# A fused attention and mixture-of-experts layer: projection copy-outs, head turnings and query parts placed at the next tile

## The edit

The copy-outs of nearly all kinds of projection tile, gate tiles too, are now held until the next tile in the lists of ScalarE and VectorE whenever attention steps stand between (`copies_later`); the second step of the latent queries (`NL`) is held with them. Head turnings, but for the last pair of the first and of the third mixer, and the query parts now stand ahead of the next tile. One more tile stands between the compressed scores (`CS`) and their turning (`CT`), taken from the tiles after the last attention unit. Weight parts are split ahead of the forget gate's step, and the first output tile takes row blocks 2 and 3 first, so that it waits for the two projection banks only at its third and fourth block.

```diff
--- before.py
+++ after.py
@@ -59,6 +59,7 @@
 FIRST_M = 1
 TR_LAG, PV_LAG = 2, 4
 BR_CHUNKS = (3, 2, 3)
+LATE_KINDS = ("fq", "fk", "fv", "nq", "cc", "ss", "sw", "mq", "mk", "mv", "g")
 
 SMALL_GATES = 7
 
@@ -136,7 +137,7 @@
     n_first_tiles = 7
     n_units, n_fox = len(units), FOX_H * NB
 
-    after_tile, after_unit = [], []
+    after_tile, before_tile = [], []
 
     def split_to(end):
         nonlocal split
@@ -147,6 +148,7 @@
     def tile(p):
 
         nonlocal tiles
+        flush(before_tile)
         split_to(tiles + NSPLIT)
         tiles += 1
         kind = pieces[p]["kind"]
@@ -162,6 +164,8 @@
             seq.extend(("RT", i) for i in range(NB))
         if kind == "o" and pieces[p]["j"] == 7:
             seq.append(("XR", 0))
+        if after_tile and after_tile[0][0] == "SM":
+            split_to(tiles + NSPLIT)
         flush(after_tile)
         if kind in ("fv", "mv", "ss", "sw"):
             after_tile.append(("VT", p))
@@ -178,11 +182,10 @@
 
     def finish(u):
         seq.append(("PV", u))
-        flush(after_unit)
         kind, h, i = units[u]
         if h % 2 == 1 and i == NB - 1 and kind in "fwm":
-            late = kind == "f" or (kind == "m" and h == MOBA_H - 1)
-            (after_tile if late else after_unit).append(("OT", ("fwm".index(kind), h // 2)))
+            late = (kind, h) in (("f", FOX_H - 1), ("m", MOBA_H - 1))
+            (after_tile if late else before_tile).append(("OT", ("fwm".index(kind), h // 2)))
 
     def unit(u, first):
 
@@ -211,7 +213,7 @@
     for u in range(n_fox):
         unit(u, 0)
         if u % NB == 0 and 1 <= u // NB < FOX_H - 1:
-            seq.append(("QS", u // NB + 1))
+            before_tile.append(("QS", u // NB + 1))
         if u % 3 == 0 and u < n_fox - 3:
             tile(p)
             p += 1
@@ -223,16 +225,16 @@
         p += 1
     for stage in ("CB", "CH0", "CH1", "CX", "CK", "CS", "CT", "CO"):
         seq.append((stage, 0))
-        if stage != "CO":
+        for _ in range({"CS": 2, "CO": 0}.get(stage, 1)):
             tile(p)
             p += 1
     flush(after_tile)
-    first, fill = p, len(pieces) - 8 - 13 - p
+    first, fill = p, len(pieces) - 8 - 12 - p
     for n, u in enumerate(range(n_fox, n_units)):
         unit(u, n_fox)
         moba = u - (n_units - MOBA_H * NB)
         if moba % NB == 0 and -NB <= moba < (MOBA_H - 1) * NB:
-            seq.append(("QS", FOX_H + moba // NB + 1))
+            before_tile.append(("QS", FOX_H + moba // NB + 1))
         while p < first + (n + 1) * fill // (n_units - n_fox):
             tile(p)
             p += 1
@@ -245,19 +247,26 @@
     return seq
 
 
-def keys_later(seq, pieces):
-
-    out_, held = [], None
+def copies_later(seq, pieces):
+
+    out_, held = [], []
     for n, it in enumerate(seq):
         kind, a = it
-        if held is not None and kind == "T":
-            out_.append(held)
-            held = None
-        if kind == "T" and pieces[a]["kind"] in ("fk", "mk", "ss", "sw") and any(
-                k in ("QK", "TR") for k, _ in seq[n:seq.index(("T", a + 1))]):
-            held = it
-            continue
-        out_.append(it)
+        if held and it == ("VT", held[0][1]):
+            out_.extend(held)
+            held = []
+        if kind == "T":
+            out_.extend(held)
+            held = []
+            after = seq[n + 1:seq.index(("T", a + 1))] if ("T", a + 1) in seq else []
+            if pieces[a]["kind"] not in LATE_KINDS or not any(k in ("QK", "TR") for k, _ in after):
+                out_.append(it)
+                continue
+            held = [it]
+        elif kind == "NL":
+            held.append(it)
+        else:
+            out_.append(it)
     return out_
 
 
@@ -267,7 +276,7 @@
     loads, pieces = weight_stream()
     units = attention_units()
     seq = mixer_order(pieces, units)
-    side_seq = keys_later(seq, pieces)
+    side_seq = copies_later(seq, pieces)
     n_pieces, n_units, n_fox = len(pieces), len(units), FOX_H * NB
 
 
@@ -1906,15 +1915,14 @@
                 wh, wl = piece_split(w_hi, p), piece_split(w_lo, p)
                 if pc["kind"] == "o":
                     half, k0 = pc["j"] // 4, 2 * (pc["j"] % 4)
-                    if pc["j"] == 0:
-                        for d in range(2):
-                            wait_proj_emptied(pe, "y", 3 * KC // 2 - 1, d)
                     last = k0 == KC - 2
                     for n, (kk, i) in enumerate([(kk, i) for i in range(NB) for kk in range(2)] if last else [
-                            (kk, i) for kk in range(2) for i in range(NB)]):
+                            (kk, i) for kk in range(2) for i in (2, 3, 0, 1)]):
                         k, t = k0 + kk, slice(P * i, P * i + P)
                         if half == 0:
                             pe.wait_ge(m_split, k + 1)
+                        if pc["j"] == 0 and kk == 0 and i < 2:
+                            wait_proj_emptied(pe, "y", 3 * KC // 2 - 1, i)
                         ins = three(bank[4 * half + i][:, :], hT_hi[:, k, t], hT_lo[:, k, t], wh[:, kk, :],
                                     wl[:, kk, :], k == 0, k == KC - 1)
                         if pc["j"] == 6:
```

## The computation

```python
h = rmsnorm(x, g)
proj = h @ w_in + b_in                    # 1024 x (3*384+6 + 256+6*64+12 + 3*384 + 3*1024)
fq, fk, fv, forget, nq, kc, vc, ks, vs, kw, vw, n_gate, mq, mk, mv, merge_logit = split(proj)
o_fox  = forgetting_attention(fq, fk, fv, forget)              # 6 heads of 64
o_c    = attention(nq, compress(kc), compress(vc))             # 4 heads, 31 compressed keys
o_s, o_w = block_attention(nq, ks, vs), window_attention(nq, kw, vw)
o_nsa  = g0 * o_c + g1 * o_s + g2 * o_w                        # gates from n_gate
o_moba = block_sparse_attention(mq, mk, mv)                    # 6 heads, causal by blocks of 256
gate   = sigmoid(merge_logit)                                  # 3 x 1024 channels
merged = gate[0] * (o_fox @ w_fox) + gate[1] * (o_nsa @ w_nsa) + gate[2] * (o_moba @ w_moba)
x = x + merged @ w_out
x = x + top2_of_top1_group_moe(rmsnorm(x, g2))                 # 16 experts, 1024 -> 256 -> 1024
return rmsnorm(x, g3)
```

## The kernel as it stood

| | before |
|---|---|
| median of 3 runs | 732.26 us |
| profiled execution, own time | 732.05 us |
| its span in the profile | 730.3 us |
| TensorE matmul busy | 680.1 us (93%) |
| VectorE busy | 440.6 us (60%) |
| ScalarE busy | 374.1 us (51%) |
| GpSimd busy | 123.3 us (17%) |
| share of TensorE in the chain that ended last | 83% |
| mean granted TensorE clock | 0.985 |

### Its profile

The page is one execution under the profiler, slowest core; times in us unless marked ns, Lnnn a source line. Parts: engine busy times, 40 slices in busy tenths (PEclk is TensorE's granted clock), DMA queues, the critical chain, the costliest instruction groups (busy, mean ns, idle before and its releaser), DMA issues.

```text
span 730.3 us, 10484 instructions
## 1 busy us (share of the span) xinstructions
PE 680.1 (93%) x3585; PEld 559.6 (77%) x3585; DVE 440.6 (60%) x901; ACT 374.1 (51%) x633; POOL 123.3 (17%) x155
## 2 busy tenths in 40 slices
PE   2999999999999999999999999999999999999970
PEld 2767878866768888888878788788888888887850
DVE  3547665631565655566545334443469999999945
ACT  6445555611244434445544222423437999998923
POOL 5650000000000000002121111222211221122130
PEclk9999999999999999999999999999999999999995
DMA  9696110154211031210213131444859999999295
GB/s 255 170 407 195 58 58 3 57 172 147 71 57 58 1 120 41 87 58 1 87 59 101 59 101 58 174 172 148 297 218 357 407 364 345 351 368 356 99 172 174
DMA packets 68214, 118.41 MB, mean 162 GB/s; under 512 B 10603, under 2 KB 44494, under 8 KB 68164
## 3 DMA queue, kind: packets, MB, share of 16 engines
q1 hardware_dynamic: 59392, 95.20, 38.1%
q0 software_dynamic: 8032, 20.42, 8.8%
q10 hardware_dynamic: 740, 2.15, 0.7%
HBM read 105.73 MB, written 19.92 MB: 172 GB/s over the span
## 4 chain that ended last, share of the span: by engine, by line
PE 83%; DVE 7%; DMA 4%; issue 3%; ACT 2%; POOL 0%; DVEq 0%; SPq 0%; POOLq 0%; ACTq 0%
PE bank L1872 21%; PE bank L1874 20%; PE bank L1873 20%; PE bank L2048 5%; PE bank L2036 3%; DMA x<-y_dram 3%; PE bank L2143 2%; PE bank L2234 2%; PE bank L2192 2%; DMA xm<-in_x 1%; PE bank L2020 1%; PE bank L2069 1%; DVE w_lo L1487 1%; PE bank L2021 1%; PE bank L2013 1%
## 5 line engine op out<-in xcount | busy, mean ns | idle before, releaser
L1872 PE MATMUL bank<-hT_hi,w_hi 128*128 128x512 f32 (+1 forms) x384 | 154.8, 403 | 2.0 <-DVE kT L1348 1.2
L1874 PE MATMUL bank<-hT_hi,w_lo 128*128 128x512 f32 (+1 forms) x384 | 150.3, 391 | 0.0
L1873 PE MATMUL bank<-hT_lo,w_hi 128*128 128x512 f32 (+1 forms) x384 | 150.0, 391 | 0.0
L1487 DVE TENSOR_TENSOR w_lo<-raw,w_hi 128x1024 fp32r<-128x1024 f32 (+2 forms) x68 | 81.4, 1198 | 104.4 <-ACT w_hi L1078 104.1
L1872 PEld LDWEIGHTS bank<-hT_hi,w_hi 128*128 128x128 f32 (+1 forms) x384 | 71.7, 187 | 18.4 <-issue 2.6
L1078 ACT ACTIVATE w_hi<-raw 128x1024 fp32r<-128x1024 f32 (+2 forms) x68 | 67.2, 990 | 33.4 <-PE bank L1874 26.7
L1874 PEld LDWEIGHTS bank<-hT_hi,w_lo 128*128 128x128 f32 (+1 forms) x384 | 71.5, 186 | 16.4
L1873 PEld LDWEIGHTS bank<-hT_lo,w_hi 128*128 128x128 f32 (+1 forms) x384 | 71.7, 187 | 14.1
L1110 ACT ACTIVATE prob<-prob,negmax 128x128 f32<-128x128 f32 (+1 forms) x80 | 44.9, 561 | 69.1 <-DVE negmax L1446 68.6
L1446 DVE CUSTOM_DVE_ANT_0 prob<-bank,master 128x128 f32<-128x128 f32 (+1 forms) x80 | 39.0, 489 | 47.0 <-PE bank L2014 21.9
L864 POOL TENSOR_SCALAR master<-dist 128x512 f32<-128x512 f32 x10 | 14.9, 1492 | 284.2 <-DVE negmax L1446 284.1
(11 more groups left out here) (344 smaller groups left out, 1409.9 us busy)
## 6 DMA issues: line engine op xcount, KB each, us to landing
raw<-in_w_in SPq DMA_DIRECT2D x18, 1024.0 KB, 5.9
raw<-in_w_in SPq DMA_DIRECT2D x11, 512.0 KB, 5.5
raw_c<-in_w_exp_down SPq DMA_DIRECT2D x10, 512.0 KB, 7.8
raw<-in_w_exp_gate SPq DMA_DIRECT2D x9, 512.0 KB, 6.1
raw<-in_w_exp_up SPq DMA_DIRECT2D x9, 512.0 KB, 12.2
y_dram<-zeros POOLq DMA_DIRECT2D x16, 256.0 KB, 7.5
over_dram<-zeros POOLq DMA_DIRECT2D x16, 256.0 KB, 10.9
raw<-in_cmp_w SPq DMA_DIRECT2D x4, 1024.0 KB, 5.7
```

The costliest lines, as they stand in the source:

```text
L1487: dve.tensor_tensor(piece_split(w_lo, a), piece_raw(a), piece_split(w_hi, a).bitcast(F32), ALU.subtract).then_inc(lo_done, 1)
L1872: pe.matmul(out_, a_hi, b_hi, start=start, stop=False)
L1873: pe.matmul(out_, a_hi, b_lo, start=False, stop=False)
L1874: return pe.matmul(out_, a_lo, b_hi, start=False, stop=stop)
```

## A guess before measuring

TensorE was taken as the bound, with 10.65 us idle to win. Named waits of 6.15 us plus 1 us of other idle time minus 1.5 us of new waits gave 726.6 us, set to 727.0, range 723.0 to 731.0.

## On the chip

The kernel now needs 1.5% more time.

The changed kernel takes 743.92 us (median of 6 runs, 738.59 to 748.33) against 732.59 us (731.12 to 734.47) before, a ratio of 1.0151 with a 95% interval of 1.0125 to 1.0177: 11.3 us slower. The forecast was 727.0 us, faster than before. The runs of the changed kernel also spread over 9.7 us, those of before over 3.4 us.

The account below looks back on a forecast made before the run.

Parts of the forecast that it names:

- TensorE bounds the stretch; only idle time can be won: From 30 to 420 us matmuls are busy 379.35 of 390 us; only the 10.65 us of idle time can be won.
- The gate tiles' copy-outs lie where almost nothing is idle, so they bring next to nothing: Gate copy-outs mostly lie in the third stretch, with 0.63 us idle, so holding them brings next to nothing.
- A second tile covers the exponential's 2.4 us wholly: Compressed probabilities' turning waits 2.4 us for the exponential; a second tile in between covers it whole.
- Turnings ahead of a tile free 2.0 us, at a price of 1.5 us for new waits: Probability turnings' 2.0 us wait behind a turned head's low part goes under 24 matmuls; six moved turnings cost 1.5 us.
- The split ahead of the forget gate frees the key copy-out (1.2 us): A projection tile waits 1.2 us for the key copy-out; splitting weight parts ahead of the forget gate should free it.
- The half term for the values' wait (0.55 of 1.1 us): The values wait 1.1 us for the scaled output; half of it, 0.55 us, was counted as won.
- The clock stays at 1.00: TensorE's granted clock was taken as 1.00 from 30 to 420 us, with no term for a change.
- the strongest way to a slower time: Six moved turnings wait 1.1 us each, other gains are lost, only 2.4 us won: 736.5 us; slower by over 0.5%: 0.05.

## Looking back

### Why the prediction was wrong

The forecast was 727.0 us, faster; measured were 743.9 us against 732.6 us. The main cause: the copy-outs of the gate tiles were held until the next tile, and one more tile was put between the compressed scores and their turning, which moved the later tiles two or three attention units earlier. With both undone and all else of the change kept, the kernel takes 729.4 us, 0.4% faster than before (ratio 0.9961, 0.9945 to 0.9977). With only the gates undone it takes 739.5 us, with only the tile undone 738.5 us. So either one, left in, costs 9 to 10 us, and both together cost 14.5 us of the changed kernel.

1. *TensorE bounds the stretch; only idle time can be won.* Right as a bound on the gain, and the wrong question: idle time can also be made. From 30 to 500 us it rose from 11.9 to 18.3 us. In the stretch from 210 to 360 us, which had 0.63 us to win, it rose to 5.75.
2. *The gate tiles' copy-outs lie where almost nothing is idle, so they bring next to nothing.* This is the step that failed worst. That a stretch has no idle time says nothing about how near it is to having some. A branch tile has two halves, in two banks; the second half needs the bank of the gate tile just ahead, 6 or 9 matmuls of 0.23 us after it starts. With the copy-out at its own place no such wait shows. Held, it stood behind the attention unit's steps and a weight part (1.06 us) in ScalarE's queue, at the two longest waits (2.2 and 2.8 us) behind query parts too (0.52 and 0.63 us at the first), and TensorE waited 7.0 us in six tiles. Holding the gates alone, in the kernel before, took it from 732.2 to 738.9 us, with 6.1 us of such waits. With the copy-out held but put ahead of those other steps the gate wait fell to 0.4 us, which shows the queue as its cause, though the time hardly moved (741.9 us): turnings of heads then waited 3.2 us for the scaled output, and idle time from 30 to 500 us fell only to 16.0 us.
3. *A second tile covers the exponential's 2.4 us wholly.* The wait did go, and a wait of 2.4 us for the key sums stood in the same place: VectorE works through softmax, weight part, key copy-outs and key sums in a row, and the tile in between only changed which step TensorE asks for first. The shift of later tiles was not looked at. It put the last turning of the second mixer's heads directly ahead of the branch tile that reads it. The tile came from those at the end, and so the last turning of the third mixer lost one covering tile. That made two waits, 3.1 us together, both gone when the tile was put back. No run parts the shift in the middle from the tile taken from the end.
4. *Turnings ahead of a tile free 2.0 us, at a price of 1.5 us for new waits.* Both terms came out about right. The 2.0 us of waits of probability turnings went, and in the first mixer idle time from 100 to 120 us went from 2.17 to 0.00 us. The head turnings themselves waited 1.3 us (0.8 + 0.5), both in the changed kernel and with the two costly parts undone. Only with the extra tile left in and the gates at their own place was it 3.8 us (3.0 + 0.8). With both parts undone, putting the turnings of the second and third mixer back made no difference (730.9 against 729.4 us, with overlapping intervals).
5. *The split ahead of the forget gate frees the key copy-out (1.2 us).* It didn't: the wait is 1.7 us. The copy-out no longer stands behind the weight part (1.16 us before), but still behind the forget gate's own steps on VectorE. These now end at 60.9 us instead of 59.2, which fits a weight part that was only moved ahead of them. The half term for the values' wait (0.55 of 1.1 us) came true in the changed kernel, where that wait is gone, but the wait is back at 1.1 us with the two costly parts undone.
6. *The clock stays at 1.00.* The sum has no term for it, and this failed. In the profiled execution, one of the slower of six, four stretches at half clock cost up to 8.5 us of matmul time, more than the 6.3 us of idle time added from 30 to 500 us. Over all runs its share is smaller. As an estimate, one minus the mean clock, times the span, has a median of 14.5 us in the six runs of the changed kernel and of 10.6 us in twelve of before: some 4 of the 11.3 us. By the windows of 2 us the granted clock is 0.50 from 342 to 346 us; matmuls there take 0.43 us, not 0.23, which is 1.2 GHz for 2.4. TensorE had been busy only 0.66 us from 338 to 340 and 1.19 us from 340 to 342. The Trainium skill ("TensorE: Matmul & The Clock Gate", the section "What's actually happening") says that the clock is set by how busy the engine has been recently; that the four falls came behind waits agrees. If so, a wait can be paid twice, once idle and once in slower matmuls. The six runs show the variation: 738.59 us at a mean clock of 0.985, 748.33 us at 0.975. That the waits cause the low clock stays open: no run held them and kept TensorE busy. With both parts undone no stretch from 210 to 500 us was low. But with only the tile undone none was either, although gate waits of up to 2.2 us stood there. The low stretch at 60 us came in most profiles behind the same wait of 1.7 us, with or without the two parts, and in one profile it did not.

The prediction named, as the strongest way to a slower time, that all six moved turnings wait 1.1 us each and other gains are lost, for 736.5 us. That is not what happened: the turnings waited 1.3 us in all, and the loss came from the gates, from the branch tiles behind the shift and in part from the clock.

The change to the first output tile, which waits for its banks later, brought nothing: the wait for a branch copy-out ahead of it (1.0 us) went, and a wait of 1.5 us for the low part of its input, 0.3 us before, came in its place.

Right in size: the gain of the rest. Of the 5.6 us forecast, 2.4 us belong to the second tile, which leaves 3.2 us. With the two costly parts undone the time is about 3 us below the kernel before. In part that is luck: the terms for the key copy-out (1.2 us) and the values (0.55 us) did not come true there, and idle time from 30 to 500 us fell by only 1.9 us, from 11.9 to 10.0 in the profiles.

### What to carry to other kernels

When a copy-out is deferred "to the next tile", find the next user of the same buffer and count the work that then stands ahead of the copy-out in its engine's queue: a next tile with two short halves asks for the bank long before a full one would. A tile taken from the end and put in the middle shifts everything behind it; list the steps between producer and reader after the shift, above all where a result is needed at once. A stretch without idle time is not a safe place for a reordering, it is where every lost microsecond shows.

### What the runs showed of the hardware

In the profile of the changed kernel TensorE's granted clock fell to 0.50 four times behind waits of 1.7 to 2.8 us in otherwise dense matmul work, each time for some 3 to 7 us. After a similar wait of 2.2 us, from 314 to 317 us, no fall followed in the same profile. Executions of one kernel differ in it: with the gates alone put back, nine runs split into a group of about 735 us at a mean clock of 0.982 to 0.983 and one of about 740 us at 0.975 to 0.978. The windows of 2 us after, around the longest fall:

```profile
338.00:340.00 2.00, 0.66 (x4) 0.42 (x4) 0.57 (x3) 1.07 (x4) 1.14 (x1) 1.00 0.00 0
340.00:342.00 2.00, 1.19 (x3) 1.03 (x4) 1.75 (x2) 1.47 (x2) 0.00 (x0) 0.51 0.02 4
342.00:344.00 2.00, 2.00 (x7) 1.51 (x6) 0.40 (x2) 0.00 (x0) 0.00 (x0) 0.50 0.00 0
344.00:346.00 2.00, 2.00 (x6) 1.58 (x5) 0.43 (x1) 0.00 (x0) 1.27 (x1) 0.50 0.00 0
346.00:348.00 2.00, 2.00 (x16) 1.93 (x15) 1.66 (x6) 0.50 (x2) 0.93 (x1) 0.78 0.00 0
```

TensorE is as busy at 342 to 346 us as anywhere, with 6 or 7 matmuls in 2 us, against 10 in the full-clock windows of projection tiles: busy time alone hides this loss, the count and the clock beside it show it.
